# Expert gather in fp32 from the scaled rows, with routing per row block and the bias parts split earlier

## What was changed

- The three bf16 parts of the rows, their copies on ACT and their differences on DVE and GpSimd are gone. `pick_s` is fp32 and a gather is 8 x 2 fp32 matmuls from `u_tok`, for every item.
- The routing up to `pick` is done per row block: block 0's right after `add_mixed(1, 1)`, block 1's after its scaled rows. `rows_turned(0)` moves behind `scaled(0)`.
- The bias parts are cut on ACT between the stick weights and on DVE between the differences of the stick sums, instead of after them.
- `ple_product(2)` moves behind the positions and counts, `ple_product(3)` behind the first gather.
- The second early half chunk goes to `fm_flat[:, 0:8 * T]` instead of `va`. Both halves of chunk 0 are issued after `ple_ps` has counted the last `ple_product`; the half chunk (1, 1) is issued before them, after the logits.

```diff
@@ block2_pe
             ple_product(0)
             logits(1)
-            for idx in range(1, 4):
-                ple_product(idx)
+            ple_product(1)
+            moe_pe(pe, ple_product)
@@ block2_act
-            for h in range(5):
-                stick_weights(h)
+            last_rows, mid_rows = (slice(NEXP * q, NEXP * q + NEXP) for q in (2, 1))
+            stick_weights(0)
+            stick_weights(1)
+            act.wait_ge(S["p_bias_in"], 64)
+            nc.scalar.activation(bgp[:, :], bgu, ACT.Copy).then_inc(S["bias_part"], 1)
+            stick_weights(2)
+            stick_weights(3)
+            act.wait_ge(S["bias_rest"], 1)
+            nc.scalar.activation(bgp[last_rows, :], bgu_rest[last_rows, :], ACT.Copy).then_inc(S["bias_part"], 1)
+            nc.scalar.activation(bgp[mid_rows, :], bgu_rest[mid_rows, :], ACT.Copy)
+            stick_weights(4)
             mix_out(0, 1)
...
             mix_out(1, 1)
-            act.wait_ge(S["p_bias_in"], 64)
-            nc.scalar.activation(bgp[:, :], bgu, ACT.Copy).then_inc(S["bias_part"], 1)
+            act.wait_ge(S["bias_rest"], 2)
+            nc.scalar.activation(bgp[last_rows, :], bgu_rest[last_rows, :], ACT.Copy).then_inc(S["bias_part"], 1)
             act.wait_ge(S["sums"], 2)
             nc.scalar.activation(rsd[:, 0:4], ps[:, 6, 400:404], ACT.Sqrt, scale=1.0 / BANK, bias=con("small")[:, 0:1]).then_inc(S["mixed"], 1)
-            last_rows, mid_rows = (slice(NEXP * q, NEXP * q + NEXP) for q in (2, 1))
-            act.wait_ge(S["bias_rest"], 1)
-            nc.scalar.activation(bgp[last_rows, :], bgu_rest[last_rows, :], ACT.Copy).then_inc(S["bias_part"], 1)
-            act.wait_ge(S["ple_ps"], 1)
-            nc.scalar.activation(p_t[:, :, :], ps[:, 4, :].rearrange("p (k n) -> p k n", k=2), ACT.Copy).then_inc(S["ple_moved"], 1)
-            nc.scalar.activation(bgp[mid_rows, :], bgu_rest[mid_rows, :], ACT.Copy)
-            act.wait_ge(S["bias_rest"], 2)
-            nc.scalar.activation(bgp[last_rows, :], bgu_rest[last_rows, :], ACT.Copy).then_inc(S["bias_part"], 1)
@@ moe_pe
+            ple_product(2)
             def gather():
                 for k in range(KD):
-                    for i in range(3 * NT):
-                        last = pe.matmul(ps[:, 7, CAP * k:CAP * k + CAP], ub[:, i // NT, i % NT, k:k + KD * (P - 1) + 1:KD], pick_s[:, i % NT, :],
-                                         start=(i == 0), stop=(i == 3 * NT - 1))
+                    for t in range(NT):
+                        last = pe.matmul(ps[:, 7, CAP * k:CAP * k + CAP], u_tok[:, t, k:k + KD * (P - 1) + 1:KD], pick_s[:, t, :], start=(t == 0), stop=(t == NT - 1))
                 last.then_inc(S["gathered"], 1)
...
-            pe.wait_ge(S["part"], 3 * NT)
+            pe.wait_ge(S["u_tok"], NT)
             pe.wait_ge(S["pick_s"], 1)
             gather()
+            ple_product(3)
@@ moe_dve_start
+            def route_rows(t):
+                dve.wait_ge(S["logits"], t + 1)
+                dve_step(nc.vector.scalar_tensor_tensor(out=lg[:, t, :], in0=ps[:, 5, NEXP * t:NEXP * t + NEXP], scalar=ssq[:, 8 + t:9 + t], in1=brow[:, :], op0=ALU.mult, op1=ALU.add))
+                dve_step(nc.vector.max(mx8[:, t, :], lg[:, t, :]))
+                dve_step(nc.vector.max_index(ix8[:, t, :], mx8[:, t, :], lg[:, t, :]))
+                dve_step(nc.vector.tensor_copy(ixf[:, t, :], ix8[:, t, :]))
+                for j in range(4):
+                    last = nc.vector.tensor_scalar(tmp4[:, t, j, :], number, ixf[:, t, j:j + 1], None, ALU.is_equal)
+                dve_step(last)
+                return nc.vector.tensor_reduce(pick[:, t, :], tmp4[:, t].rearrange("p j e -> p e j"), AX, ALU.add)
             scaled(0)
+            rows_turned(0)
             add_mixed(1, 1).then_inc(S["x_summed"], 1)
-            dve.wait_ge(S["bias_part"], 3)
-            first_rest(0)
+            route_rows(0)
             rows_turned(1)
             scaled(1)
-            first_rest(1)
-            dve.wait_ge(S["rest1"], NT)
-            dve.wait_ge(S["part"], 5)
-            nc.vector.tensor_tensor(rest[:, 1, :], rest[:, 1, :], ub[:, 1, 1], ALU.subtract).then_inc(S["rest2"], 1)
+            route_rows(1).then_inc(S["picked"], 1)
@@ moe_act
             root(0)
-            part(0, 0)
-            part(1, 0)
+            act.wait_ge(S["ple_ps"], 1)
+            nc.scalar.activation(p_t[:, :, :], ps[:, 4, :].rearrange("p (k n) -> p k n", k=2), ACT.Copy).then_inc(S["ple_moved"], 1)
             root(1)
-            part(2, 0)
-            part(0, 1)
-            part(1, 1)
-            ple_out(0)
-            part(2, 1)
...
@@ sync
+            sp.wait_ge(S["logits"], NT)
+            sp.dma_start(*early_part(1, 1)).then_inc(S["early_in1"], 16)
             sp.wait_ge(S["ple_ps"], 1 + NT)
             sp.dma_start(*early_part(0, 0)).then_inc(S["early_in0"], 16)
-            sp.wait_ge(S["part"], 4)
-            sp.wait_ge(S["rest1"], NT)
             sp.dma_start(*early_part(0, 1)).then_inc(S["early_in0"], 16)
-            sp.wait_ge(S["logits"], NT)
-            sp.dma_start(*early_part(1, 1)).then_inc(S["early_in1"], 16)
```

More of the change, by code:

```diff
@@ L1477, in block2_dve @@
                     nc.vector.tensor_tensor(stick_z(h), stick_z(h), ps[:, 6 + h % 2, 0:3 * P], ALU.subtract).then_inc(S["after_read"], 1)
-            dve.wait_ge(S["bias_part"], 1)
-            nc.vector.tensor_tensor(bgu_rest, bgu, bgp[:, :], ALU.subtract).then_inc(S["bias_rest"], 1)
+                    if h == 1:
+                        dve.wait_ge(S["bias_part"], 1)
+                        nc.vector.tensor_tensor(bgu_rest, bgu, bgp[:, :], ALU.subtract).then_inc(S["bias_rest"], 1)
+                    if h == 3:
+                        rows2 = slice(2 * NEXP, 3 * NEXP)
+                        dve.wait_ge(S["bias_part"], 2)
+                        nc.vector.tensor_tensor(bgu_rest[rows2, :], bgu_rest[rows2, :], bgp[rows2, :], ALU.subtract).then_inc(S["bias_rest"], 1)
             dve.wait_ge(S["mixed"], 13)
@@ L1492, in add_mixed @@
                 return last
[L1494 to L1497, removed]
             def rows_turned(t):
@@ L1509, in block2_dve @@
             add_mixed(1, 0).then_inc(S["x_summed"], 1)
-            bias_last()
-            rows_turned(0)
             moe_dve_start(dve, add_mixed, rows_turned)
         NLIST = NEXP + MAXOVER + 1
-        ub = fm[:, :, :].rearrange("p a b -> p (a b)").bitcast(BF16)[:, 0:3 * NT * D].rearrange("p (s t d) -> p s t d", s=3, t=NT)
-        u_tok, rest = va, zb
+        u_tok = va
         g_row = fm_flat[:, 12 * T:12 * T + D]
@@ L1523, in hybrid_two_block_kernel @@
         flat8 = lambda b: b[:, :, :].rearrange("p a b -> p (a b)")
-        early = ((fm_flat[:, 16 * T:24 * T], flat8(va)), (flat8(oat), flat8(ht)))
+        early = ((fm_flat[:, 16 * T:24 * T], fm_flat[:, 0:8 * T]), (flat8(oat), flat8(ht)))
         bgp = sb("bgp", [3 * NEXP, 2048], BF16)
@@ L1538, in hybrid_two_block_kernel @@
         tmp4 = extra[:, 0, 0:512].rearrange("p (a j e) -> p a j e", a=4, j=4)
-        gate_t = zb[0:NEXP, 1, 512:512 + T]
+        gate_t = extra[0:NEXP, 1, 1792:1792 + T]
         xst = zb[:, 0, 0:KD * CAP].rearrange("p (k s) -> p k s", k=KD)
@@ L1545, in hybrid_two_block_kernel @@
         pg = extra[:, 1, 1536:1536 + NT * 2 * CAP].rearrange("p (t a s) -> p t a s", t=NT, a=2)
-        pick_s = sb("pick_s", [P, NT, CAP], BF16)
+        pick_s = sb("pick_s", [P, NT, CAP])
         bsel = sb("bsel", [3 * NEXP, CAP], BF16)
@@ L1579, in moe_pool, with moe_pe @@
         def moe_pool(pool):
-            pool.wait_ge(S["rest1"], 1)
-            pool.wait_ge(S["part"], 2)
-            nc.gpsimd.tensor_tensor(rest[:, 0, :], rest[:, 0, :], ub[:, 1, 0], ALU.subtract).then_inc(S["rest2"], 1)
             pool.wait_ge(S["u_tok"], NT)
             pool.dma_start(g_row, I["g_final_2"].partition_broadcast(P)).then_inc(S["row_in"], 16)
-        def moe_pe(pe):
+        def moe_pe(pe, ple_product):
             pe.wait_ge(S["picked"], 1)
[L1588 to L1591, removed]
+            pe.matmul(ps[:, 5, 64:64 + NEXP], con("earlier"), pick[:, 0, :], start=True, stop=True)
+            pe.matmul(ps[:, 5, 64 + NEXP:P], con("earlier"), pick[:, 1, :], start=True, stop=False)
+            pe.matmul(ps[:, 5, 64 + NEXP:P], con("ones"), pick[:, 0, :], start=False, stop=True).then_inc(S["positions"], 1)
             for t in range(NT):
-                last = pe.matmul(ps[0:NEXP, 1, 0:1], pick[:, t, :], con("ones")[:, 0:1], start=(t == 0), stop=(t == NT - 1))
+                last = pe.matmul(ps[0:NEXP, 6, T:T + 1], pick[:, t, :], con("ones")[:, 0:1], start=(t == 0), stop=(t == NT - 1))
             last.then_inc(S["counts"], 1)
+            ple_product(2)
             def gather():
                 for k in range(KD):
-                    for i in range(3 * NT):
```

(30 more changed lines are left out.)

## The computation

```python
h = h + mixed @ w_o[i]
h = h + moe(rmsnorm_2(h, g_moe[i]), w_router[i], b_router[i], w_gu[i], b_gu[i], w_dn[i], b_dn[i])
u = rmsnorm_2(h, g_ple[i])
h = h + jax.nn.sigmoid(u @ w_ple_gate[i]) * (p[i] @ w_ple_proj[i])

def moe(u, ...):
    logits = jnp.dot(xt, w_router) + b_router
    top_logit, top_e = lax.top_k(logits, TOP_K)
    gate = jax.nn.softmax(top_logit, axis=-1)
    ...                                   # rows of xt grouped by expert
    hh = jnp.dot(xs, w_gu[e]) + b_gu[e]   # xs: the rows of one expert
    glu, lin = jnp.split(hh, 2, axis=-1)
    glu = jnp.minimum(glu, SWIGLU_LIMIT)
    lin = jnp.clip(lin, -SWIGLU_LIMIT, SWIGLU_LIMIT)
    act = glu * jax.nn.sigmoid(SWIGLU_ALPHA * glu) * (lin + 1.0)
    return jnp.dot(act, w_dn[e]) + b_dn[e]   # then times the gate, summed per token
```

## Baseline

| | |
|---|---|
| median of 3 executions | 1669.09 us (1668.89 to 1671.2) |
| profiled execution | 1670.47 us, span 1668.6 us |
| mean granted PE clock | 0.978 |
| PE / DVE / ACT / POOL busy | 91% / 32% / 26% / 5% |
| HBM | 496.67 MB read, 298 GB/s over the span |
| chain that ended last | PE 47%, DMA 40%, DVE 7%, ACT 2%, issue 1% |

### One profiled run, no edit

The page is one execution under the profiler, slowest core; times in us unless marked ns, Lnnn a source line. Parts: engine busy times, 40 slices in busy tenths (PEclk is TensorE's granted clock), DMA queues, the critical chain, the costliest instruction groups (busy, mean ns, idle before and its releaser), DMA issues.

```text
span 1668.6 us, 24359 instructions
## 1 busy us (share of the span) xinstructions
PE 1522.1 (91%) x10035; PEld 885.3 (53%) x10035; DVE 528.8 (32%) x900; ACT 436.1 (26%) x650; POOL 85.4 (5%) x95
## 2 busy tenths in 40 slices
PE   3998897989889998999999999999999999999996
PEld 3985796978676865344434343433434334343435
DVE  4347377456555536121111111111211111111115
ACT  4234455454243355111101111110111101111115
POOL 2003200530000000000000000000000000000000
PEclk9997999999899999999999999999999999999998
DMA  6551361035525175699999999999999999999990
GB/s 221 173 183 48 102 199 54 4 102 202 183 88 177 51 269 213 258 429 429 428 428 428 429 430 429 428 428 428 429 430 427 428 428 429 430 429 428 428 397 25
DMA packets 67827, 498.47 MB, mean 299 GB/s; under 512 B 4504, under 2 KB 6576, under 8 KB 41568
## 3 DMA queue, kind: packets, MB, share of 16 engines
q1 hardware_dynamic: 66336, 494.14, 72.5%
q0 software_dynamic: 1440, 3.60, 0.6%
HBM read 496.67 MB, written 1.05 MB: 298 GB/s over the span
## 4 chain that ended last, share of the span: by engine, by line
PE 47%; DMA 40%; DVE 7%; ACT 2%; issue 1%; SPq 0%; ACTq 0%; DVEq 0%
DMA ring<-in_w_gu_dram 40%; PE ps L315 18%; PE ps L1613 12%; PE ps L1633 3%; PE ps L1906 1%; PE ps L1209 1%; PE ps L327 1%; PE ps L1600 1%; PE ps L335 1%; PE ps L1641 1%; DVE ring_r L404 1%; DMA ring<-in_w_out_dram 1%; PE ps L852 1%; PE ps L834 1%; PE ps L851 1%
## 5 line engine op out<-in xcount | busy, mean ns | idle before, releaser
L1613 PE MATMUL ps<-ring,zb 128*64 128x512 f32 x2080 | 463.5, 595 | 43.1 <-DMA ring<-in_w_gu_dram 43.1
L1613 PEld LDWEIGHTS ps<-ring,zb 128*64 128x64 f32 x2080 | 144.6, 137 | 342.9 <-issue 247.8
L1633 PE MATMUL ps<-ring,extra 128*64 128x512 f32 x1056 | 233.9, 595 | 0.0
L1881 DVE TENSOR_SCALAR extra<-ps 128x512 f32<-128x512 f32 x33 | 22.8, 692 | 592.8 <-PE ps L1613 592.8
L404 DVE TENSOR_TENSOR ring_r<-ring,ring_r 128x4096 fp32r<-128x4096 f32 (+1 forms) x28 | 122.7, 4387 | 108.8 <-ACT ring_r L394 108.5
L315 PE MATMUL ps<-ht_r,ring_r 128*128 128x256 f32 x768 | 140.1, 285 | 8.3 <-POOLq L111 7.9
L1633 PEld LDWEIGHTS ps<-ring,extra 128*64 128x64 f32 x1056 | 73.1, 137 | 137.3 <-issue 137.3
L1758 ACT ACTIVATE extra<-extra 128x512 f32<-128x512 f32 x33 | 20.8, 631 | 475.6 <-DVE extra L1881 475.6
L394 ACT ACTIVATE ring_r<-ring 128x4096 fp32r<-128x4096 f32 (+1 forms) x32 | 115.1, 3598 | 97.0 <-DMA ring<-in_w_in_dram 58.8
L315 PEld LDWEIGHTS ps<-ht_r,ring_r 128*128 128x128 f32 x768 | 121.1, 194 | 8.8 <-DVEq L111 8.8
L1600 PEld LDWEIGHTS ps<-pick_s,fm 128*128 128x128 bf16 x1632 | 101.2, 169 | 27.5 <-issue 27.5
(11 more groups left out here) (463 smaller groups left out, 1651.9 us busy)
## 6 DMA issues: line engine op xcount, KB each, us to landing
ring<-in_w_gu_dram SPq DMA_DIRECT2D x130, 2048.0 KB, 24.7
ring<-in_w_dn_dram SPq DMA_DIRECT2D x66, 2048.0 KB, 20.7
ring<-in_w_in_dram SPq DMA_DIRECT2D x23, 2048.0 KB, 9.6
ring<-in_w_branch_a_dram SPq DMA_DIRECT2D x2, 2048.0 KB, 8.4
ring<-in_w_branch_b_dram SPq DMA_DIRECT2D x2, 2048.0 KB, 7.6
ring<-in_w_out_dram SPq DMA_DIRECT2D x2, 2048.0 KB, 9.0
ring<-in_w_o_dram SPq DMA_DIRECT2D x2, 2048.0 KB, 7.7
ring<-in_w_ple_gate_dram SPq DMA_DIRECT2D x2, 2048.0 KB, 24.8
```

Source lines behind the costliest of these rows:

```text
L1613: last = pe.matmul(ps[64 * (n % 2):64 * (n % 2) + CAP, 4 + n // 2, :], xst[:, k, :], rows[k % 2][:, BANK * n:BANK * n + BANK], start=False ...
L1633: last = pe.matmul(ps[64 * n:64 * n + CAP, 6, :], act_t[:, j, 64 * c:64 * c + CAP], ring[:, 4 + c, D * j + BANK * n:D * j + BANK * n + BAN ...
L1881: nc.vector.tensor_scalar(glu, ps[:, 4, :], 7.0, None, ALU.min).then_inc(S["glu"], 1)
```

## Forecast, written ahead of the run

Experts bound by their weights; the end moves with item 0 freeing its ring slots and PE work behind the last weights. Terms -0.4 + 1.6 + 0.7 + 0.7 = +2.6 us, slightly discounted, gave 1671.2 us, range 1667.5 to 1674.5.

## Measured

The edit cost 10.7% of the run time.

The kernel after took 1854.49 us (median of 4 runs, 1852.45 to 1855.49) against 1669.67 us for the kernel before (4 runs, 1668.89 to 1671.2): a ratio of 1.1069, with a 95% interval of 1.1031 to 1.1106. The prediction was 1671.2 us, and its range ended at 1674.5 us.

A forecast was written before the change was run, and what follows sets the result against it.

The forecast's parts named there:

- the size of the gather: Each item's gather: 32 fp32 weight loads and matmuls, priced from the router's 1.87 us for 16, about 3.75 us against 3.08.
- a gather inside an item costs nothing: Later items, bound by their weights: PE works 3.65 us on a last chunk, the next coming 25.49 us later; cost nothing.
- the forecast 0.7 us more: Longer fp32 gather, exposed twice: in item 0 ahead of its second matrix and behind the first matrix's last chunk; 0.7 us each.
- lose 1.6 us to a low clock: Item 0, after PE idles some 6 us: the same 1.6 us loss expected as after an earlier 3.7 us idle.
- The hand-over: Router to first expert product: first gather near 652.5 instead of 661.6 us, expert product near 665.4 instead of 665.84, gaining 0.4.
- The loads of the first half chunks of expert weights: Item 0, behind the last product of p: 2 MB at 431 GB/s and about 2 us of latency, 7.2 us.
- The prediction's sum: Whole kernel: -0.4 + 1.6 + 0.7 + 0.7 = +2.6 us, discounted a little because the clock may recover sooner.
- +1.9 and +0.7: End of the kernel: last weights landing 1.9 us later, and 0.7 us more PE work behind them.
- The strongest way to the other side: PE through logits and products 4 us earlier, clock up: end 1666 us, or 1665 with cheaper gather; over 0.2% faster 0.11.

## Looking back

### Why the prediction was wrong

**What made the kernel 11% slower.** The experts run as items of at most 64 tokens, and each item's rows are gathered by a product with a 0/1 matrix. The change made that gather an fp32 product whose weight load reads 128 fp32 columns that lie 32 bytes apart. Such a load takes 244 ns (7.80 us for 32) and a contiguous one 116 ns (3.72 us for 32). There are 34 gathers, and their second price is the clock, which falls in them. With the rows laid out contiguously, and nothing else of the change undone, the kernel took 1682.3 us instead of 1854.5: that layout is 172 of the 185 us.

**The step that failed: the size of the gather.** The prediction gave the fp32 gather 3.75 us against 3.08 us for the three bf16 parts. Only a size was wrong in this step, not the mechanism. It took the price from the router's logits, 1.87 us for 16 loads, and that is the right price of an fp32 load of 128 *contiguous* columns, as the 3.72 us with contiguous rows show. But the router reads `ht[:, j, P * t:P * t + P]` and the gather `u_tok[:, t, k:k + KD * (P - 1) + 1:KD]`. The profile prints both as 128x128 f32. The distance of the columns stands in the code alone, and the row was carried over by its printed form.

**The step that fell with it: "a gather inside an item costs nothing".** The prediction took the items to be bound by the loads of their weights, as they were before. Before, an item had 27.3 us of PE work against 29.4 us of weights, so 2.1 us of slack. At the forecast 0.7 us more it would have held. The gather brought 4.8 us more, the low clock behind it about 2 us, and the item became 34.1 us, bound by PE. The 32 items behind item 0 then paid what went beyond the slack: 34.1 us each instead of a mean of 29.0 us (927.8 us by 32; the first of them ran ahead of their weights), 163.7 us in all. Another 20.4 us lie ahead of item 1. The DMA's share of the chain, which is followed back from the last instruction, went from 40% to 2%, which is the short form of the same.

**The clock: foreseen in one place, missed in another.** It was forecast that PE would stand idle for 6 us ahead of item 0's first product and lose 1.6 us to a low clock behind that. With contiguous rows and the bias copy waiting for its own loads, PE was idle from 658 to 664 us, and the first 16 matmuls took 5.64 us, against 3.44 us before: 2.2 us lost, against 1.6 forecast. What wasn't foreseen is a clock that falls while PE is busy throughout: in the slow gather it went from 1.00 to 0.50, and the spreading behind it (the product that adds an item's outputs to the rows of their tokens) took 3.72 us instead of 1.92 in the later items. Even in the kernel with contiguous rows and the split wait it was 0.50 from 689 to 691 us, although PE was busy all the time from 671 us on, and item 0's second matrix took 8.24 us instead of 7.02. With the slow gather cut into two halves, at two places of an item, the kernel took 1832.9 us, and some of the spreadings were fast again. The low clock isn't what makes the gather slow: its loads keep one pace, 9 to 10 in 2 us, at either level. Nor would the kernel have been saved by a clock that holds. Between the gather and the second matrix an item took 5.14 us in the slow kernel and 2.80 us with contiguous rows, so 2.3 us are the clock's. An estimate from these is an item of 34.1 - 2.3 = 31.8 us, still 2.4 us more than its weights take. So of the 4.7 us that an item lay above its weights, about half needed the fallen clock, and the fall came with the slow loads: with contiguous rows both were gone.

**The hand-over (from the router to the first expert product): the order was right, one wait was missed.** The change also let the work ahead of the experts start earlier and put the last product of the embedding p behind the first gather. The prediction had the first gather at 652.5 us, the end of the last product of p at 658.1 and the first expert product at 665.4 us. The kernel after had them at 655.9, 666.9 and 674.2. The longer gather and a product of p at half the clock are 5.4 us of that (7.47 for 3.75 us and 3.47 for 1.79). The rest is mostly a wait that the sum left out. The first copy of the bias parts was moved between the stick sums together with its wait on a semaphore that also counts the load of p, and that load landed only at 606.85 us. The remaining sums stand behind that copy on ACT and DVE and came late, and with them the router's first logits, at 642.6 us for 639.8. With contiguous rows and that wait split, gather, end of the product and first expert product came at 651.6, 656.9 and 664.1 us, each within 1.3 us of the forecast. The loads of the first half chunks of expert weights, 7.2 us in the prediction though its own terms add to 6.9 (2 MB at 431 GB/s and 2 us), took 6.81 us. The kernel took 1675.0 us, a ratio of 1.0014 (0.9987 to 1.0041) to the kernel before. The prediction's sum was +2.6 us, which this interval (-2 to +7 us) contains and can't confirm; the two profiled executions differ by 2.9 us. That closeness is in part luck. The last weights landed 2.3 us later and the work behind them took 0.4 us more, where the forecast had +1.9 and +0.7; and in the first of these the product started 1.7 us sooner, not 0.4, while the low clock cost 3.4 us, not 1.6. The two steps that failed, a gather sized by the wrong row and a wait left out, were 172 us and about 8 us (a ratio to the kernel before of 1.0063 without the split wait, 1.0014 with it). In the two traces the first gather comes 7.0 us sooner with the split wait: 4.4 us are the start of the logits, and 1.6 a product of p that took 3.48 us in the one and 1.91 us in the other.

**What the range left out.** The strongest way to the other side was sought among faster outcomes, and the range's upper end was 3.3 us above the middle. The one change that is repeated 34 times, on an engine with 2.1 us of slack an item, was priced by analogy and given no range of its own. A doubled load price adds 32 times 116 ns, 3.7 us an item, which is past the slack, and that alone would have put a second, far slower case beside the first.

### What to carry to other kernels

Before a row prices a new matmul, compare the step of its weight operand as well as shape and type: an fp32 load at a step of 16 or 32 bytes cost twice a contiguous one in these gathers (244 and 239 ns against 116), a bf16 load at 32 bytes no more than one at 16. If rows are written once and gathered often, let the write do the reordering; here rearranged views on one VectorE operation, at 0.75 us more for each of its two calls, brought the kernel from 1854.5 to 1682.3 us. Multiply every term inside a loop by its trips and hold it against the slack of one trip, and when work moves to an earlier place, look at everything that the semaphore it waits for counts.

### What the runs showed of the hardware

- Time of a PE weight load with its short matmul, 128 columns: bf16 at steps of 16 and 32 bytes 63 and 60 ns; fp32 contiguous 116 ns; fp32 at 16 bytes 239 ns (7.66 us by 32), at 32 bytes 244 ns. The Trainium skill, in "Advanced Engine Details and Errata", section "Memory Cachelines", says that accesses in SBUF run at full speed while they stay in one 16 byte line and pay when each goes to another; the fp32 loads agree. For bf16 no run here shows it, since no contiguous load was measured. The Trainium skill's page "SBUF — State Buffer", section "Door 1: The DMA port swizzle", puts the free step at 4 fp32 values or 8 bf16 values. There the measurements differ on both sides and decide: 4 fp32 values cost as much as 8 (7.66 and 7.80 us a gather), and 16 bf16 values cost no more than 8 (60 and 63 ns a load).
- The Trainium skill, in "TensorE: Matmul & The Clock Gate", section "Weight-path perf modes — Fast Weight Load (FWL) and DoubleRow", says that loads of 128 columns that aren't fp32 are read as four parallel chunks. The 60 ns against 116 ns agree with a faster path for bf16. Whether it is also what hides the step, no run here shows.
- The transposes of the scaled residual also load fp32 columns 32 bytes apart, and eight of them took 0.89 us at full clock in the chain of the kernel before, 111 ns each. Four transposes of p, with columns 8 bytes apart, took 0.49 us, 122 ns each. So the step didn't double every fp32 load; why those were spared stays open.
- The granted clock fell from 1.00 to 0.50 in gathers in which PE and its weight loads were busy all the time (4.00 of 4.00 us). It stayed at 1.00 through the contiguous gathers of 3.72 us in the later items; behind that of item 0 it was 0.50 for 2 us. A full busy column is no sign that the clock holds; the clock column has to be read for itself.
